# Half of the late adaLN weight tiles move from TensorE to VectorE in a streaming-encoder step

## The chip, the cores and the metric

One Trainium2 chip, all 8 cores. Each core runs the same program on its own share of the tokens (16 sample tokens and 64 prompt tokens of its own, and all 512 prompt tokens where keys and values are concerned); the cores don't talk to one another. The metric is the device time of the slowest core in microseconds.

## The reference, cut to what matters

One layer of a hybrid encoder. A condition vector c (two of them per core: the prompt's and the sample's) gives six modulation vectors; two are needed at once, four late. The rest of the layer is projections, two attentions, gates and an expert retrieval.

```python
def _adaln(c, w_ada, b_ada):
    h = jax.nn.silu(c) @ w_ada + b_ada          # (B, 2048) @ (2048, 12288)
    return jnp.split(h[:, None, :], 6, axis=-1)

sh1, sc1, g1, sh2, sc2, g2 = _adaln(c, w_ada, b_ada)
xm = _rmsnorm(x, norm_mix) * (1 + sc1) + sh1
fq, fk, fv, logf, bq, bk, bv, ga, gb = _mixer_inputs(xm, w_in, b_forget)   # xm @ w_in, cut up
ya = fox_fn(fq, fk, fv, logf); yb = band_fn(bq, bk, bv)
merged = sigmoid(ga) * (ya @ w_branch_fox) + sigmoid(gb) * (yb @ w_branch_band)
x = x + g1 * (merged @ w_out)
xf = _rmsnorm(x, norm_ffn) * (1 + sc2) + sh2
x = x + g2 * _peer(xf, ...)                     # product-key experts, gathered from memory
```

## The kernel before, in words

There are two stages. `mix_stage` covers everything up to the attention outputs and the gate rows; `tail_stage` covers branch, output and query products and the experts.

**The weight stream.** All weights of `mix_stage` and the first products of `tail_stage` come through one stream of 512 KB tiles (128 partitions x 1024 fp32), in an order planned ahead (`plan`), through a ring of `RAW` = 8 buffers (`weight_raw`). SyncE issues the loads (`WeightStream.load`, L163): the load of tile n waits until tile n-8 has been released. A tile is of one of two kinds. "whole" tiles are read by TensorE as they are and released when it has used them (`whole_used`). The others are split for an exact product in a faster format: ScalarE rounds the tile to `weight_hi` (L175), then POOL or VectorE subtracts it from the raw tile to get `weight_lo` (`subtract`, L186), which releases the raw buffer (`divided`). Only `SPLIT` = 3 pairs of hi and lo exist, so ScalarE rounds a tile when TensorE has finished the one three before it. `earlier_splits` moves a split tile ahead of at most 3 whole ones in the load order; `split_limits` says how far ahead of a step each engine rounds or subtracts.

**Who subtracts.** Tiles of keys and values ("kv", "part", "forget") are POOL's; tiles of the query heads ("head") and of the gates ("wide", 64 tiles) are VectorE's.

**The order.** `mix_schedule` writes out one list of steps by hand; every engine walks through that list in order and does its own part of each step. First come the 64 adaLN tiles that are needed at once (8 blocks of 8 tiles), with the first key/value parts between them. Then come 24 slots, each with two kv tiles, one or two head or wide tiles between and behind them, one or two steps of attention, and about 5 of the 128 late adaLN tiles in a run. What is left of the wide tiles (27) is done behind the last slot, three between any two of the last steps of attention; they are the "wide remainders".

**Late adaLN.** 16 blocks of 512 outputs, 8 tiles each, in 4 groups of 4 blocks (`NBLK`). `Ada.multiply_tile` (L238) multiplies the condition (128 features x 32 columns, two of them used) with 256 columns, on four column groups of the array, so that four partial sums lie in four quadrants of a bank. `Ada.copy` (L253) takes the finished bank to `ada_rows`. When a group has its four blocks, `Ada.join` (L279) adds the quadrants by a product with `add_pair`, and VectorE adds the bias (L289, `ada_late`); it is stored and read again in `tail_stage`.

**VectorE's other work in a slot.** It takes each finished pair of kv tiles out of PSUM (L1058 to L1060), copies v, probabilities and heads (L1076, L1080, L1048, L1050), and does the softmax (L942, L953, L955). All of it stands in the order of the list, so a VectorE step delays all VectorE steps behind it.

## Time and profile before

| | |
|---|---|
| time, 3 runs | 1530.77 us median (1529.1 to 1535.58) |
| profiled execution | 1529.33 us; span of its slowest core, core 4: 1527.5 us |
| spans of the 8 cores | 1510.0 to 1527.5 us, granted clock 0.928 (core 4) to 0.949 |
| busy over the span | PE 1320.1 us (86%), VectorE 582.5 us (38%), POOL 334.4 us (22%), ScalarE 245.4 us (16%) |
| PE busy in 40 slices, tenths | 6799899999999897999987989997669668677776 |
| DMA busy in 40 slices, tenths | 9999675687878676867798999999999999999996 |
| adaLN tiles on TensorE (L238) | 1536 matmul records for 192 tiles, 110.5 us busy |
| rounding, subtraction | ScalarE 162 x 1059 ns; VectorE 96 x 1294 ns; POOL 66 x 2448 ns |

Reading it: the slices are 38.2 us each. The 8 records of one adaLN tile are its four products in two passes each; the four column groups run side by side, so the busy time of a group of records is less than their number times their mean. The end of a matmul is modelled, so a busy PE is no measure of how full its pipeline is. DMA busy is the mean share over the core's 16 DMA engines.

### The profile page before, as it was taken

Reading aid. Unit: us, or ns where it says so; the run is one execution under the profiler, and the core shown is the slowest. Engines: PE = TensorE matmul, PEld = TensorE weight load, DVE = VectorE, ACT = ScalarE, POOL = GpSimd, SP = SyncE. Lnnn points to the kernel's source line nnn. Section 1 sums busy time; section 2 is a strip of 40 time slices with the busy share of each in tenths; the row PEclk is TensorE's granted clock in tenths of the full one; section 3 lists DMA queues with packets and bytes.
Section 4 is the critical chain, followed back from the end, with each engine's and each line's share of the span. In section 5 each row is a group of like instructions: output and inputs, shape, how many; then the busy total and the mean of one; then the engine's idle time right before and its main releaser. Section 6 shows DMA issues by size and latency. Waiting matters only on the chain. (4 is left out here: it accounts for less than half of the span.)

```text
span 1527.5 us, 19146 instructions; the slowest of 8 cores (1510.0 to 1527.5 us)
## 1 busy us (share of the span) xinstructions
PE 1320.1 (86%) x8122; PEld 862.4 (56%) x8122; DVE 582.5 (38%) x1182; ACT 245.4 (16%) x286; POOL 334.4 (22%) x249
## 2 busy tenths in 40 slices
PE   6799899999999897999987989997669668677776
PEld 4388787898989585788835333344214314323421
DVE  2253524232223132222355112347707805733721
ACT  2122322222222121222233100110000000000001
POOL 0233222122212221222100100022223233233321
PEclk9598787999999999999999999999989999989989
DMA  9999675687878676867798999999999999999996
GB/s 294 328 288 277 197 232 184 188 255 222 267 237 273 203 269 233 292 254 273 266 293 291 289 316 311 313 308 335 340 333 336 341 336 338 337 338 336 336 341 237
DMA packets 101837, 436.74 MB, mean 286 GB/s; under 512 B 15742, under 2 KB 16086, under 8 KB 79942
## 3 DMA queue, kind: packets, MB, share of 16 engines
q1 hardware_dynamic: 71128, 260.82, 52.7%
q0 software_dynamic: 23040, 167.78, 32.2%
q10 hardware_dynamic: 7584, 6.91, 1.6%
q8 instruction: 64, 1.05, 0.3%
q14 instruction: 21, 0.17, 0.0%
HBM read 432.13 MB, written 3.34 MB: 285 GB/s over the span
## 5 line engine op out<-in xcount | busy, mean ns | idle before, releaser
L346 PE MATMUL psum<-xm_split,weight_hi 128*128 128x264 f32 x1600 | 266.9, 289 | 1.2 <-POOL weight_lo L186 1.2
L186 POOL TENSOR_TENSOR weight_lo<-weight_raw,weight_hi 128x1024 fp32r<-128x1024 f32 x66 | 161.5, 2448 | 478.1 <-ACT weight_hi L175 478.0
L175 ACT ACTIVATE weight_hi<-weight_raw 128x1024 fp32r<-128x1024 f32 x162 | 171.2, 1059 | 525.6 <-PE psum L346 257.5
L346 PEld LDWEIGHTS psum<-xm_split,weight_hi 128*128 128x128 f32 x1600 | 225.5, 191 | 14.4 <-issue 10.1
L186 DVE TENSOR_TENSOR weight_lo<-weight_raw,weight_hi 128x1024 fp32r<-128x1024 f32 x96 | 123.8, 1294 | 234.6 <-ACT weight_hi L175 234.2
L1332 PE MATMUL psum<-token_hi,pick_tokens 128*128 128x512 f32 x320 | 143.5, 448 | 45.7 <-DVE hidden L1649 45.4
L1339 PE MATMUL psum<-expert_rows_low,group_weights 128*32 128x512 f32 x320 | 115.8, 676 | 61.7 <-DMA expert_rows_high<-in_expert_v,expert_index 34.8
L346 PE MATMUL psum<-xm_split,weight_lo 128*128 128x264 f32 x800 | 164.1, 287 | 0.0
L1339 PE MATMUL psum<-expert_rows_high,group_weights 128*32 128x512 f32 x320 | 118.5, 696 | 21.2 <-DMA expert_rows_high<-in_expert_v,expert_index 21.2
L238 PE MATMUL psum<-weight_raw,const_cond 128*32 128x256 f32 x1536 | 110.5, 422 | 22.1 <-DMA weight_raw<-in_w_ada 21.3
L1333 PE MATMUL psum<-token_lo,pick_tokens 128*128 128x512 f32 x320 | 126.1, 394 | 0.0
L346 PEld LDWEIGHTS psum<-xm_split,weight_lo 128*128 128x128 f32 x800 | 125.6, 191 | 0.0
L1332 PEld LDWEIGHTS psum<-token_hi,pick_tokens 128*128 128x128 f32 x320 | 59.9, 187 | 115.9 <-DVE hidden L1649 104.0
L1649 DVE CUSTOM_DVE_ANT_0 expert_rows_low<-expert_rows_low,psum 128x1024 f32<-128x1024 f32 x82 | 96.9, 1219 | 67.5 <-PE psum L1333 43.9
L1649 DVE CUSTOM_DVE_ANT_0 expert_rows_high<-expert_rows_high,psum 128x1024 f32<-128x1024 f32 x78 | 92.2, 1219 | 43.8 <-PE psum L1333 27.4
L1339 PEld LDWEIGHTS psum<-expert_rows_low,group_weights 128*32 128x32 f32 x320 | 27.2, 121 | 141.0 <-issue 141.0
L363 PE MATMUL psum<-xm_split,weight_hi 128*128 128x264 f32 x512 | 94.3, 312 | 5.9 <-POOL weight_lo L186 5.9
L1447 POOL DMA_INDIRECT expert_rows_low<-in_expert_u,expert_index x41 | 38.7, 944 | 254.2 <-DVEq L1639 157.8
L363 PEld LDWEIGHTS psum<-xm_split,weight_hi 128*128 128x128 f32 x512 | 81.1, 219 | 13.6 <-issue 6.9
L238 PEld LDWEIGHTS psum<-weight_raw,const_cond 128*32 128x32 f32 x1536 | 45.3, 115 | 69.9 <-DMA weight_raw<-in_w_ada 36.4
L1236 PE MATMUL psum<-weight_raw,mixer_out 128*80 128x512 f32 x128 | 59.2, 624 | 11.5 <-PEq L617 7.7
L1333 PEld LDWEIGHTS psum<-token_lo,pick_tokens 128*128 128x128 f32 x320 | 60.4, 189 | 8.3 <-issue 0.7
(238 smaller groups left out, 1482.7 us busy)
## 6 DMA issues: line engine op xcount, KB each, us to landing
weight_raw<-in_w_ada SPq DMA_DIRECT2D x192, 512.0 KB, 9.1
weight_raw<-in_w_wide SPq DMA_DIRECT2D x64, 512.0 KB, 8.5
weight_raw<-in_w_kv SPq DMA_DIRECT2D x48, 512.0 KB, 8.0
weight_raw<-in_w_heads SPq DMA_DIRECT2D x32, 512.0 KB, 7.5
weight_raw<-in_w_branch SPq DMA_DIRECT2D x32, 512.0 KB, 9.9
weight_raw<-in_w_out SPq DMA_DIRECT2D x32, 512.0 KB, 7.5
weight_raw<-in_w_peer_query SPq DMA_DIRECT2D x32, 512.0 KB, 5.6
weight_raw<-in_w_kv_first SPq DMA_DIRECT2D x16, 512.0 KB, 9.6
```

The costliest lines, as they stand in the source:

```text
L175: act.activation(self.hi[j % SPLIT][:], self.raw[:, n % RAW], ACT.Copy).then_inc(self.rounded, 1)
L186: eng.tensor_tensor(self.lo[j % SPLIT][:], self.raw[:, n % RAW], self.hi[j % SPLIT][:].bitcast(F32), ALU.subtract).then_inc(self.divided[w ...
L238: mm = pe.matmul(bank[q * QUAD:(q + 1) * QUAD, at], self.cond_act[:, step * 4 + q, :], w[:, q * NARROW:(q + 1) * NARROW], start=(step == 0 ...
L346: mm = pe.matmul(out[h][:, 0:HALF], w[:, at], x[:, chunk, h * HALF:(h + 1) * HALF], start=(chunk == 0 and j == 0), stop=(chunk == DC - 1 a ...
L363: mm = pe.matmul(out[h][:, 0:HALF], w[:, at], x[:, chunk, h * HALF:(h + 1) * HALF], start=(i == 0 and way == 0), stop=(i == CHUNKS - 1 and ...
L1236: mm = pe.matmul(out, x(chunk), w[:, kk * WIDE:(kk + 1) * WIDE], start=(chunk == 0), stop=(chunk == tiles * KPT - 1), skip_group_check=True)
L1332: pe.matmul(c.bank(b + q), lhs, x_hi[:, at], start=True, stop=False)
L1333: mm = pe.matmul(c.bank(b + q), lhs, x_lo[:, at], start=False, stop=True)
L1339: mm = pe.matmul(c.bank(b)[q * QUAD:(q + 1) * QUAD, :], wide_w[:, g, :], rows(n * per_block + PART + g)[:, blocks[b]], start=(n == 0 and g ...
L1447: pool.indirect_dma_start(out=rows(i), out_offset=None, in_=table, in_offset=bass.IndirectOffsetOnAxis(ap=idx_t[:, n, at:at + 1], axis=0)) ...
L1649: dve.tensor_tensor_reduce(out=rows(i)[:, at], in0=rows(i)[:, at], in1=c.bank(b, 2), scale=1.0, scalar=0.0, op0=ALU.mult, op1=ALU.add, acc ...
```

## The change

Three edits, and what they drag along.

1. **Late adaLN.** Of each group of 4 blocks, the last 2 are no longer TensorE's (`ON_PE` = 2): their 64 tiles get the new kind "sum". VectorE reads such a tile as it lies in the ring, [128 features, 2 chunks, 512 columns], and for each chunk and each of the two conditions multiplies it by the condition (one scalar per partition) and adds it to an accumulator of 128x512 in SBUF: four instructions per tile. It then releases the buffer (`sum_used`), for which SyncE waits. The partition sum is taken at the join, where each of the two blocks needs two products with `add_all` (a column of ones), which accumulate in its quadrant.
2. **Order.** TensorE's and VectorE's tiles alternate within a run of late adaLN tiles; a run stops at the end of a group.
3. **Wide tiles.** Every wide tile with an odd number (32 of 64, in the slots and in the remainders) is subtracted by POOL instead of VectorE.

For space, `x_rstd`, `prob` and `prob_t` share a buffer, `forget_past` lies in `sample_prob`, the forget rows in `value_or_pad`; two of the four `ada_rows` are now accumulators.

```diff
+    def sum_tile(self, dve, n, i):
+        g, q = divmod(n - ADA_FIRST, NBLK)
+        if i == 0 and g:
+            dve.wait_ge(*self.c.full_at[self.joined_slot[g - 1]])
+        w = self.ws.next_sum(dve)
+        for kk in range(KPT):
+            chunk, at = i * KPT + kk, slice(kk * WIDE, (kk + 1) * WIDE)
+            for cond in range(2):
+                acc, by = self.sums[q][cond][:], self.cond_act[:, chunk, cond:cond + 1]
+                if chunk == 0:
+                    op = dve.tensor_scalar(acc, w[:, at], by, None, ALU.mult)
+                else:
+                    dve.wait_ge(self.sum_step, self.steps - 1)
+                    op = dve.scalar_tensor_tensor(out=acc, in0=w[:, at], scalar=by, in1=acc, op0=ALU.mult, op1=ALU.add)
+                op.then_inc(self.sum_step, 1)
+                self.steps += 1
+        dve.wait_ge(self.sum_step, self.steps)
+        dve.sem_inc(self.ws.sum_used, 1)
...
     def join(self, pe, g):
-        pe.wait_ge(self.rows_ready, ADA_FIRST + (g + 1) * NBLK)
-        for q in range(NBLK):
-            mm = pe.matmul(a[q * QUAD:(q + 1) * QUAD, :], self.k["add_pair"][:], self.rows[q][:], start=True, stop=True,
-                           skip_group_check=True)
+        pe.wait_ge(self.rows_ready, ADA_FIRST + (g + 1) * ON_PE)
+        pe.wait_ge(self.sum_step, (g + 1) * (NBLK - ON_PE) * 2 * DC)
+        for cond in range(2):
+            for q in range(ON_PE if cond else 0, NBLK):
+                by, rows = (self.k["add_pair"], self.rows[q]) if q < ON_PE else (self.k["add_all"][:, cond * QUAD:(cond + 1) * QUAD],
+                                                                                 self.sums[q][cond])
+                mm = pe.matmul(a[q * QUAD:(q + 1) * QUAD, :], by[:], rows[:], start=(cond == 0), stop=(cond == 1 or q < ON_PE),
+                               skip_group_check=True)
...
     def load(self, sp, until):
-                if kind == "whole":
-                    sp.wait_ge(self.whole_used, self.count[before] + 1)
+                if kind in UNSPLIT:
+                    sp.wait_ge(self.whole_used if kind == "whole" else self.sum_used, self.count[before] + 1)
...
-    ada = [(n, i) for n in range(ADA_FIRST, ADA_BLOCKS) for i in range(WIDE_TILES)]
+    ada = [(ADA_FIRST + g * NBLK + pair + way, i) for g in range(LATE_GROUPS) for pair in range(ON_PE) for i in range(WIDE_TILES)
+           for way in (0, ON_PE)]
...
+            if step[0] == "wide" and step[2] % 2:
+                kind = "pool"
```

## Rows read from the trace of the kernel before

**Rows 1.** Busy time by engine in five stretches of the span; the first line names columns.
```profile
core 4: us, PE busy (x) PEld busy (x) DVE busy (x) ACT busy (x) POOL busy (x), PEclk, DMA share, GB/s
0.00:150.00 150.00, 124.10 (x1008) 93.32 (x1008) 53.39 (x93) 31.54 (x46) 33.84 (x20) 0.81 0.95 297
150.00:213.00 63.00, 57.10 (x405) 47.49 (x409) 29.74 (x47) 19.16 (x23) 17.75 (x8) 0.78 0.75 235
213.00:760.00 547.00, 527.92 (x4502) 455.76 (x4493) 158.72 (x276) 128.83 (x133) 127.02 (x55) 0.96 0.74 242
760.00:835.00 75.00, 65.02 (x368) 37.88 (x366) 44.07 (x55) 30.13 (x31) 0.00 (x0) 0.93 0.86 279
835.00:1527.50 692.50, 545.94 (x1848) 227.97 (x1848) 296.55 (x714) 35.71 (x55) 155.78 (x166) 0.94 0.97 323
```

**Rows 2.** The same stretches, L238 alone (PE busy, PEld busy, clock, DMA share, GB/s).
```profile
150.00:213.00 63.00, 7.87 (x108) 3.42 (x112) 0.78 0.75 235
213.00:760.00 547.00, 59.25 (x929) 27.52 (x920) 0.96 0.74 242
760.00:835.00 75.00, 2.80 (x48) 1.46 (x48) 0.93 0.86 279
```

**Rows 3.** Timeline of one slot: start us, duration us, engine, line, instruction.
```profile
441.78 0.17 DVE L1058 COPY kv_new<-psum 128x16 f32<-128x16 f32 x1 [5.28 <-PE psum L346]
...
461.79 0.17 DVE L1058 COPY kv_new<-psum 128x16 f32<-128x16 f32 x1 [5.29 <-PE psum L346]
...
462.66 1.29 DVE L1076 COPY cum_or_v_bias<-psum 128x512 f32<-128x512 f32 x2
...
464.27 2.37 PE L238 MATMUL psum<-weight_raw,const_cond 128*32 128x256 f32 x40
...
467.09 1.23 DVE L186 TENSOR_TENSOR weight_lo<-weight_raw,weight_hi 128x1024 fp32r<-128x1024 f32 x1 [1.58 <-ACT weight_hi L175]
...
475.58 1.78 DVE L186 TENSOR_TENSOR weight_lo<-weight_raw,weight_hi 128x1024 fp32r<-128x1024 f32 x1 [7.26 <-ACT weight_hi L175]
...
482.52 0.17 DVE L1058 COPY kv_new<-psum 128x16 f32<-128x16 f32 x1 [4.73 <-PE psum L346]
```

**Rows 4.** The four joins on TensorE, group of instructions from 200 to 860 us.
```profile
L279 PE MATMUL psum<-ada_rows,const_first 128*32 128x512 f32 x32 | 4.3, 604 | 0.9 <-DVE ada_rows L253 0.9
```

**Rows 5.** Groups of VectorE instructions: busy us, mean ns, idle before them.
```profile
L955 DVE TENSOR_SCALAR prob<-prob,stat 128x512 f32<-128x512 f32 x8 | 4.5, 562 | 0.3
...
L1050 DVE SCALAR_TENSOR_TENSOR q_t<-psum,q_small 128x80 f32<-128x80 f32 x16 | 3.9, 242 | 0.6
...
L289 DVE TENSOR_TENSOR ada_late<-ada_late,psum 128x512 f32<-128x512 f32 x4 | 2.8, 688 | 1.8 <-PE psum L279 1.8
...
L1553 DVE SCALAR_TENSOR_TENSOR x_norm<-x_norm,norm_cols,ada_rows 80x2048 f32<-80x2048 f32 x1 | 2.3, 2343 | 0.0
```

**Rows 6.** Timelines of VectorE and POOL where their subtractions meet.
```profile
334.48 2.38 POOL L186 TENSOR_TENSOR weight_lo<-weight_raw,weight_hi 128x1024 fp32r<-128x1024 f32 x1 [13.27 <-ACT weight_hi L175]
...
336.14 1.78 DVE L186 TENSOR_TENSOR weight_lo<-weight_raw,weight_hi 128x1024 fp32r<-128x1024 f32 x1 [7.37 <-ACT weight_hi L175]
...
541.31 1.22 DVE L186 TENSOR_TENSOR weight_lo<-weight_raw,weight_hi 128x1024 fp32r<-128x1024 f32 x1
541.43 3.36 POOL L186 TENSOR_TENSOR weight_lo<-weight_raw,weight_hi 128x1024 fp32r<-128x1024 f32 x1 [16.20 <-ACT weight_hi L175]
```

**Rows 7.** Waits of SyncE's queue and of TensorE, 213 to 760 (835) us: total, times, longest.
```profile
SPq L163 <- PE psum L238: 199.3, 33, 12.4
SPq L163 <- DVE weight_lo L186: 182.8, 57, 10.6
...
PE psum L238 <- DMA weight_raw<-in_w_ada: 6.0, 4, 3.1
...
PE psum L346 <- POOL weight_lo L186: 1.2, 3, 0.9
```

**Rows 8.** Waits from 760 to 835 us.
```profile
PEld psum L308 <- DVE gate_staged L1043: 5.7, 3, 2.9
```

More of the change, by code:

```diff
@@ L109, in full_slot @@
         return self.slot(u)
+UNSPLIT = ("whole", "sum")
 class WeightStream:
@@ L123, in __init__ @@
         self.divided = {who: c.sem(f"weight_divided_{who}") for who in ("pool", "dve")}
-        self.split_used, self.whole_used = c.sem("weight_split_used"), c.sem("weight_whole_used")
+        self.split_used, self.whole_used, self.sum_used = (c.sem(f"weight_{n}_used") for n in ("split", "whole", "sum"))
         self.count = []
         self.cut = []
-        seen = {"whole": 0, "split": 0, "pool": 0, "dve": 0}
+        seen = {"whole": 0, "sum": 0, "split": 0, "pool": 0, "dve": 0}
         for kind, _ in plan:
-            both = "whole" if kind == "whole" else "split"
+            both = kind if kind in UNSPLIT else "split"
             self.count.append(seen[both])
@@ L132, in __init__ @@
             seen[both] += 1
-            if kind != "whole":
+            if kind not in UNSPLIT:
                 seen[kind] += 1
-        self.split_at = [n for n, (kind, _) in enumerate(plan) if kind != "whole"]
+        self.split_at = [n for n, (kind, _) in enumerate(plan) if kind not in UNSPLIT]
+        self.sum_at = [n for n, (kind, _) in enumerate(plan) if kind == "sum"]
+        self.used_sum = 0
         self.whole_at = [n for n, (kind, _) in enumerate(plan) if kind == "whole"]
@@ L220, in __init__ @@
         self.cond_act = k["cond"]
-        self.rows = [c.sb(f"ada_rows{b}", [P, WIDE]) for b in range(NBLK)]
+        self.rows = [c.sb(f"ada_rows{b}", [P, WIDE]) for b in range(ON_PE)]
+        self.sum_step, self.steps = c.sem("ada_sum_step"), 0
         self.features = c.sb("ada_features", [P, ADA_FIRST * 4, 2])
-        self.late = c.sb("ada_late", [P, WIDE])
         self.dram = c.nc.dram_tensor("ada_pairs", [LATE_GROUPS, 2, D], F32, kind="Internal").ap()
@@ L227, in __init__, with take_sums @@
         self.turned_slot, self.joined_slot = {}, {}
+    def take_sums(self, tmp):
+        self.rows += [self.c.sb(f"ada_rows{b}", [P, WIDE], F32, tmp) for b in range(ON_PE, NBLK)]
+        self.sums = {q: [self.rows[q], self.c.sb(f"ada_sums{q}", [P, WIDE], F32, tmp)] for q in range(ON_PE, NBLK)}
+        self.late = self.c.sb("ada_late", [P, WIDE], F32, tmp)
+    def sum_tile(self, dve, n, i):
[16 more added lines that the diff above has]
+        dve.sem_inc(self.ws.sum_used, 1)
     def multiply_tile(self, pe, n, i):
+        n = self.turn_of(n)
         bank = self.c.bank(4 + n % 2)
@@ L400, in some_ada @@
     def some_ada(count):
-        for n, i in ada[:count]:
+        while count and ada:
+            n, i = ada.pop(0)
             steps.append(("ada", n, i))
+            count -= 1
             if i == WIDE_TILES - 1 and n % NBLK == NBLK - 1:
                 joins.append((n - ADA_FIRST) // NBLK)
-        del ada[:count]
+                return
     def some_wide(count):
@@ L462, in mix_schedule @@
     done = 2 * NBLK * WIDE_TILES - adas
-    first = (done + adas * sample // len(heavy)) // WIDE_TILES * WIDE_TILES - done
+    first = (done + adas * sample // len(heavy)) // (2 * WIDE_TILES) * (2 * WIDE_TILES) - done
     def ada_until(h):
@@ L520, in earlier_splits @@
         at = len(moved)
-        if tile[0] != "whole":
-            while at and len(moved) - at < AHEAD and moved[at - 1][0] == "whole" and passed[at - 1] < SPLIT - 1:
+        if tile[0] not in UNSPLIT:
+            while at and len(moved) - at < AHEAD and moved[at - 1][0] in UNSPLIT and passed[at - 1] < SPLIT - 1:
                 at -= 1
@@ L555, in mix_stage @@
         ws.take_split_tiles(tmp)
+        ada.take_sums(tmp)
         with ExitStack() as before:
@@ L765, in _ @@
                         pe.wait_ge(pad_ready, r + 1)
-                        pe.wait_ge(ada.rows_ready, sum(s[0] == "ada" for s in steps[:steps.index(step)]) // WIDE_TILES)
+                        pe.wait_ge(ada.rows_ready, sum(s[0] == "ada" and not by_dve(s) for s in steps[:steps.index(step)]) // WIDE_TILES)
                         pe.wait_ge(exped, place[step])
```

66 lines of the change are left out of this document (41 added, 25 removed).

## The prediction

> **What bounds the kernel now.** I first compared the cores: they differ by 17 us, the slowest is core 4, and its trace is the one read here. Then I cut its span into stages [rows 1]. Up to 150 us the DMA is 0.95 busy: the start waits for weights, and the change does nothing there. From 150 to 213 us nothing is full (PE 57.1 of 63 us, clock 0.78). From 213 to 760 us, the 24 slots, PE is busy 527.9 of 547 us while VectorE has 158.7, POOL 127.0 and the DMA 0.74: the slots are TensorE's. From 760 to 835 us, the wide remainders, PE has 65.0 of 75 us and VectorE 44.1: a mixture of short chains. From 835 us the DMA is 0.97 busy at 323 GB/s to the end, which means that the tail is set by bytes. It is not touched by the change, and begins when the mix stage ends. So the total moves by what the stretch from 150 to 835 us moves, one for one, and there the question is whether TensorE's list of work really gets shorter.
>
> The waits confirm it [rows 7]: in the slots PE waited 6.0 us for adaLN tiles and 1.2 us for POOL's lows; SyncE's queue, on the other hand, spent 199.3 us waiting for TensorE to free adaLN tiles and 182.8 us for VectorE's subtractions. The stream is held back by use, not by bandwidth: at 242 GB/s it runs well below the 323 GB/s of the tail.
>
> **The part that TensorE loses.** One run of 5 adaLN tiles is 40 records in 2.37 us at full clock [rows 3], 0.474 us a tile. Over the slots L238 is 59.25 us for 929 records, or 116 tiles, 0.51 us each; before them it is 7.87 us for 13.5 tiles, 0.58 each at the lower clock [rows 2]. Of the 128 late tiles 64 leave. About 58 leave the slots, 3 the stretch before, 3 the one behind (48 records there are 6 tiles, 0.47 each). By the run: 64 x 0.474 = 30.3 us. By the groups: 58 x 0.51 + 3 x 0.58 + 3 x 0.47 = 32.7 us. I take 31 off; the two ends are 30.3 and 32.7. Nothing covers this work, as PE is busy on both sides of it.
>
> **What the joins gain.** A join is 8 records; four are 4.3 us, 1.08 us each [rows 4], because four column groups run side by side. Now it is 12 records, the last four of them on two groups that must follow their own first products. At the least they cost the side-by-side pitch, (1.08 - 0.60)/7 = 0.07 us each, 0.3 us; at the most two passes in a row, 2 x 0.6 = 1.2 us. Four joins: 1.1 to 4.8 us; I take 2.4. The wait for VectorE's last sum is free: the join stands one slot later, behind two kv tiles (12 us).
>
> **What VectorE gains.** Four instructions of 128x512 per tile. No row shows this instruction at this shape. The same instruction takes 242 ns at 80 columns and 2343 ns at 2048, 1.07 ns a column, which gives 242 + 432 x 1.07 = 703 ns at 512; a two-input add at 128x512 is 688 ns, a multiplication by a scalar, as in the first chunk, 562 [rows 5]. Successive operations overlap a little: two copies of 0.69 take 1.29 [rows 3]. So 0.60 to 0.70 each, 2.4 to 2.8 a tile; the wait on the operation before the last costs nothing while one is in flight, the wait for the last one at the end of each tile some 0.1. I take 2.8 us a tile: 64 x 2.8 = 179 us. Against that 32 wide subtractions of 1.23 us leave (39 us), and the row copies of 8 blocks (5.5 us).
>
> Is it covered? A slot is the distance of two pair copies at L1058: 461.79 - 441.78 = 20.0 us and 482.52 - 461.79 = 20.7 us [rows 3]. VectorE is busy 158.7/24 = 6.6 us of it [rows 1]. With 2.5 sum tiles it is 6.6 + 7.0 = 13.6 us, and the new slot on TensorE is 20.3 - 1.2 = 19.1 us. In order: at 461.8 the pair's copies, v, one low, the head's rounding; then it waited 1.6 us and did the next low at 467.09; then nothing for 7.3 us until 475.58, and then 4.7 us until 482.5 [rows 3]. The sums fall into the 7.3 us hole and run over it by 0 to 1.5 us (2 or 3 tiles: 5.6 or 8.4 us); the low behind it is of the tile that TensorE wants only after 482.5, so it has 5 us more. Covered, with some 4 us to spare in a slot.
>
> **The collision with POOL.** Where POOL's subtraction ran from 334.48 to 336.86, VectorE's, begun at 336.14, took 1.78 and ended 1.06 after POOL's end; where VectorE began at 541.31, POOL's, begun 0.12 later, took 3.36 instead of 2.38, that is, 1.0 longer [rows 6]. The two don't run at the same time: the second waits for the first. The new scalar_tensor_tensor has two SBUF inputs like that subtraction. POOL had 55 operations in 24 slots [rows 1], 2.3 a slot, and gets one more in the last twelve, where wide tiles stand between the kv tiles. The sums take up a third of a slot, so one of the three would meet them by its place alone; I take one to one and a half, that is 2.4 to 3.6 us more for VectorE, which then has 16 to 17 us of a 19.1 us slot. Covered still, but thinly. It is the first thing to go wrong. The Trainium skill (SBUF — State Buffer, section "Who interferes with whom") has the rule: a VectorE instruction with two SBUF inputs contends with a GpSimd instruction that reads SBUF, and whichever issues second blocks for the whole of the other. By that rule this trace agrees (1.78 and 3.36 us). If every POOL subtraction of a slot met the sums by it, the slot would be the rival of the second kind below; if none did, this term would be nil.
>
> **The ring.** A sum tile is released by VectorE, up to 8 us after TensorE would have done it. SyncE, in order, then holds the loads behind it, splits among them. In the slot at 464 us all the five adaLN tiles were free by 466.6 and the eight loads behind them needed 8 x 512 KB at 323 GB/s = 13 us, to about 480; the next run of adaLN tiles comes at 485. Now the last of the five is free at about 474 to 477, two loads are left behind it, 3.3 us plus some 2 to start: 480 again. So the late release costs little, but the 5 us of slack is all there is; in the last slots, where wide tiles stand for heads, the slot is shorter and the stream goes nearer to its limit. From below this costs 0, from above one PE wait of 1 us in each slot, 24. I take 5 us for all waits that come back in the slots and in the stretch before (where VectorE also does the norm, 29.7 of 63 us, and three sum tiles are 8.4 us in it).
>
> **Wide tiles on POOL.** In the slots both engines have room, nothing. In the remainders VectorE gives up 13 or 14 subtractions of 1.23 us and POOL takes them at 2.4; by the collision a pair takes 3.6 instead of 2.5 us, 1.8 a tile, when one follows another; POOL in turn isn't behind the attention's waits. TensorE waited 5.7 us there for `gate_staged`, which stood behind VectorE's lows [rows 8]. From -5 (that wait gone) to +0.6 x 27/2 = +8. The stage takes 75 us for some 30 tiles, 2.5 each, so 1.8 is mostly under it. I take 0. The other edits of buffers add no instruction.
>
> **Sum.** -31 + 2.4 + 5 + 0 = -23.6 us. The profiled execution took 1529.3 us (span 1527.5 and 1.8 around it), so 1505.7 there; the median of the runs is 1.4 above it: 1507 us.
>
> **Rivals.**
> *Gain eaten by waits (25%).* The 1.2 us a slot come back as PE waiting for the stream or for a late copy: for it speaks that SyncE is already waiting on adaLN tiles most of all [rows 7] and that VectorE's spare time is 2 to 4 us; against it, that both have that slack on average. Of 29 us some 15 stay away: -29 + 15 = -14, 1517 us; up to all of it, 1531 us.
> *VectorE becomes the bound (16%).* The other side. If each of three POOL subtractions met the sums, VectorE would have 6.6 + 7.0 + 7.2 = 20.8 us and still wait some 1.5 us for TensorE's and ScalarE's handshakes (7 us are idle before copies now, most of it because TensorE is late). It decides from the point where this passes 20.3 us, today's slot. At 21.3 us the slots are 24 x 1.0 = 24 us longer, and with the joins 1557 us; at the point itself, 1533 us. Against it: the second POOL subtraction of a slot comes in the middle of a kv tile, where VectorE waits anyway.
> *All of it and more (11%).* No waits come back and the `gate_staged` wait goes: -32.7 + 1.1 - 5 = -36.6, 1494 us.
> *The forecast (48%),* with 1500 to 1514 us as its own range: -30 to -16.
>
> Under 0.5% (7.7 us) this kernel's runs can't tell a change from none. Faster, under 1523 us: the forecast 48, the last 11, and 12 of the first rival, whose middle is 1517 but whose spread reaches to 1531: 71%. Same, 1523 to 1538: the other 13 of it and 3 of the second, just past its point: 16%. Slower: the remaining 13 of the second, 13%. The range leaves out half of the case below the forecast (5%) and the 13% above: 1496 to 1536 us.
>
> **What the new profile would show.** L238 with 1024 records in all and some 31 us less between 150 and 835 us; 240 scalar_tensor_tensor of 128x512 and 16 multiplications by a scalar, each 0.65 to 0.75 us, more where POOL is at work; PE still over 93% busy in the slots, VectorE at 330 to 400 us there; SyncE waiting for VectorE's sums instead of L238; the tail at the same length. I would be wrong if the mean of the new instruction is above 1 us, if PE shows waits for `weight_raw` or for VectorE's copies above 20 us in the slots, or if the remainders grow by more than 8 us.

## The result, and the profile after

The changed kernel takes 1564.28 us (median of 5 runs, 1557.78 to 1618.86) where the kernel before took 1530.77; the ratio is 1.0189 with an interval of 1.0142 to 1.0236. In two of the five runs (1598.03 and 1618.86 us) the cores of one die ran at a lower clock, and the ratio leaves such runs out. By the ratio it is slower by some 29 us where I forecast 24 us less. That it is slower is clear; whether by more than 2% is not.

The slowest core of the profiled execution is core 6 (1556.8 us). To stay on one core I read core 4 here, whose span went from 1527.5 to 1546.4 us. Its start in the kernel before was long for a reason of its own (see the last section), so the loss behind the start is larger than that difference. First the stages, cut where core 4 now reaches the same copies; last column but two is the clock. The third stage, which the prediction calls the 24 slots, also holds the stretch ahead of the first slot's copy of its pair of kv tiles (at 282.9 us in the kernel before).

```profile
core 4: us, PE busy (x) PEld busy (x) DVE busy (x) ACT busy (x) POOL busy (x), PEclk, DMA share, GB/s
150.00:211.00 61.00, 52.27 (x393) 44.09 (x392) 42.98 (x52) 18.61 (x22) 27.29 (x12) 0.94 0.70 228
211.00:771.20 560.20, 507.29 (x3980) 437.69 (x3979) 343.08 (x482) 127.32 (x130) 166.44 (x69) 0.94 0.68 234
771.20:847.70 76.50, 61.35 (x349) 34.69 (x348) 40.71 (x52) 30.20 (x31) 35.24 (x14) 0.93 0.86 285
847.70:1546.40 698.70, 543.52 (x1848) 227.85 (x1848) 297.08 (x715) 35.70 (x55) 155.68 (x166) 0.94 0.96 321
```

Against [rows 1]: in the slots PE is busy 20.6 us less (507.3 for 527.9), and the stage is 13 us longer. PE was idle 19 us in it and is idle 53 us now: 34 us more waiting, where the prediction took 5 us. PE is busy 90.6% of it, not over 93%. VectorE, at 343 of 560 us, isn't full, nor is the DMA.

Next the groups over the whole span, on the slowest core (line, engine, operation, count; busy us, mean ns; idle before and its releaser).

```profile
L278 PE MATMUL psum<-weight_raw,const_cond 128*32 128x256 f32 x1024 | 80.6, 426 | 38.8 <-DMA weight_raw<-in_w_ada 38.7
L262 DVE SCALAR_TENSOR_TENSOR ada_rows<-weight_raw,const_cond,ada_rows 128x512 f32<-128x512 f32 x120 | 120.9, 1008 | 6.4 <-DVE ada_sums L262 6.4
L262 DVE SCALAR_TENSOR_TENSOR ada_sums<-weight_raw,const_cond,ada_sums 128x512 f32<-128x512 f32 x120 | 109.5, 912 | 0.0
```

The adaLN products went from 1536 records in 110.5 us to 1024 in 80.6: 29.9 us less, though on two different cores (79.5 us on core 4, 31.0 less). The new instruction costs 0.75 us alone; its means are 1008 and 912 ns because some of them collide with POOL's subtractions (numbers in the account of the prediction). Then the waits of the slots, core 4, which answer to [rows 7] (total, times, longest).

```profile
SPq L169 <- DVEq L266: 247.9, 58, 15.0
SPq L169 <- PE psum L278: 71.4, 12, 10.7
...
PE psum L278 <- DMA weight_raw<-in_w_ada: 17.7, 9, 4.1
PE psum L731 <- DVE kv_pair L1062: 11.7, 1, 11.7
PE psum L391 <- POOL weight_lo L192: 9.4, 7, 3.7
PE psum L831 <- ACT rstd_or_prob L951: 6.1, 1, 6.1
```

ScalarE's waits for kv tiles, before and after, core 4:

```profile
ACT weight_hi L175 <- DMA weight_raw<-in_w_kv: 43.4, 19, 14.2
...
ACT weight_hi L181 <- DMA weight_raw<-in_w_kv: 132.0, 24, 16.1
```

L266 is the release of a sum tile. SyncE waits 248 us for it, ScalarE waits 132.0 us for kv tiles to arrive (43.4 before), and PE now waits for adaLN tiles (6.0 before), for POOL's lows of kv tiles (1.2 before), and once for 11.7 us in front of L731.

To see where the time went I marked in each core's trace the copy of each slot's pair of kv tiles and the copies of the gate rows, and took the mean of the eight cores of the one profiled execution. Slot n ends with the copy of its pair, so "slots 2-6" runs from the first pair's copy to the sixth's. The "last run and join" goes from the 24th pair's copy to the fifth gate copy: the last run of late adaLN tiles and, in most versions, the join of group 3 (groups count from 0). The stretches add up to the mean span.

```
                     start  slots  slot  slots  slot  slots  last run   rest of     tail
                      to 1   2-6    7    8-12    13   14-24  and join  remainders
before               273.6  101.2  18.6   97.9  21.0  237.2    15.8      54.5      697.2
after                278.6   93.5  24.3   95.2  23.9  257.6    25.8      50.8      699.1
sums_alone           279.4   93.4  25.2   95.5  22.4  253.8    25.3      49.3      696.0
sums_from_const      278.8   93.5  25.7   91.8  18.3  252.2    25.2      49.7      697.8
sums_half_work       276.0   93.5  25.4   93.2  18.6  248.5    21.6      50.2      697.7
order_only           274.1   97.4  23.5   96.2  19.1  249.1    15.8      55.2      696.2
wholes_first         279.6   93.5  21.1   91.7  19.3  245.5    26.0      49.6      697.7
capped_join_later    279.0   93.5  19.7   97.0  21.8  251.2    26.1      53.6      698.3
all_mended           271.0   93.0  19.8   92.2  19.2  243.1    25.9      54.8      700.6
spread_end           270.8   93.0  19.8   92.2  19.2  243.2    16.3      63.6      697.5
two_groups_mended    271.9   93.0  20.3   92.2  19.2  243.8    22.1      51.9      696.2
two_groups_even      277.4  105.4  17.6  100.6  22.0  235.8    16.0      54.5      697.7
pool_alone           277.2  102.8  18.6   97.9  21.3  237.6    14.9      54.8      697.7
spread_end_pool      274.0   93.1  20.0   92.2  20.2  240.1    16.5      66.5      696.6
```

The gain is there: slots 2 to 6 are 7.7 us shorter, and the tail is about as long as before (+1.9). But five places are longer: the start (+5), slot 7 (+5.7), slot 13 (+2.9), slots 14 to 24 (+20.4), the last join (+10). The experiments ask what each of them is.

A caution on the stretches: the new order rule also moves tiles from one stretch to another. By the two lists of steps, slots 2 to 6 held 24 late tiles and now hold 18, slots 8 to 12 held 24 and hold 20, slots 14 to 24 held 50 and hold 58. `order_only` below has this order with all tiles on TensorE, and slots 2 to 6 take 97.4 us in it. So 3.8 of the 7.7 us are work that stands later now, and 3.9 us, 0.8 a slot, are what the nine tiles gave that left TensorE (9 x 0.474 = 4.3 us by the prediction's price).

### The profile page after: what moved, and what is told of

Read it like the earlier page. It is cut to its first block and busy times, and to the rows that moved or that the text cites. A ratio compares the mean times of both kernels' runs of the same rounds, so it can differ in the third digit from the quotient of the medians.

```text
span 1556.8 us, 18512 instructions; the slowest of 8 cores (1540.3 to 1556.8 us)
## 1 busy us (share of the span) xinstructions
PE 1290.4 (83%) x7626; PEld 843.3 (54%) x7626; DVE 768.1 (49%) x1398; ACT 245.4 (16%) x286; POOL 417.9 (27%) x281
## 5 line engine op out<-in xcount | busy, mean ns | idle before, releaser
L192 POOL TENSOR_TENSOR weight_lo<-weight_raw,weight_hi 128x1024 fp32r<-128x1024 f32 x98 | 244.4, 2498 | 514.5 <-ACT weight_hi L181 514.5
L391 PE MATMUL psum<-xm_split,weight_lo 128*128 128x264 f32 x800 | 167.8, 292 | 0.0
L1394 PE MATMUL psum<-expert_rows_low,group_weights 128*32 128x512 f32 x320 | 112.0, 657 | 63.7 <-DMA expert_rows_high<-in_expert_v,expert_index 32.5
L1394 PE MATMUL psum<-expert_rows_high,group_weights 128*32 128x512 f32 x320 | 112.6, 662 | 23.7 <-DMA expert_rows_high<-in_expert_v,expert_index 23.6
L391 PEld LDWEIGHTS psum<-xm_split,weight_lo 128*128 128x128 f32 x800 | 129.1, 196 | 0.0
L192 DVE TENSOR_TENSOR weight_lo<-weight_raw,weight_hi 128x1024 fp32r<-128x1024 f32 x64 | 89.2, 1395 | 78.5 <-ACT weight_hi L181 76.3
L262 DVE SCALAR_TENSOR_TENSOR ada_rows<-weight_raw,const_cond,ada_rows 128x512 f32<-128x512 f32 x120 | 120.9, 1008 | 6.4 <-DVE ada_sums L262 6.4
L1704 DVE CUSTOM_DVE_ANT_0 expert_rows_high<-expert_rows_high,psum 128x1024 f32<-128x1024 f32 x78 | 92.2, 1219 | 43.9 <-PE psum L1388 25.2
L278 PE MATMUL psum<-weight_raw,const_cond 128*32 128x256 f32 x1024 | 80.6, 426 | 38.8 <-DMA weight_raw<-in_w_ada 38.7
L262 DVE SCALAR_TENSOR_TENSOR ada_sums<-weight_raw,const_cond,ada_sums 128x512 f32<-128x512 f32 x120 | 109.5, 912 | 0.0
```

What stands on the lines that cost most here:

```text
L192: eng.tensor_tensor(self.lo[j % SPLIT][:], self.raw[:, n % RAW], self.hi[j % SPLIT][:].bitcast(F32), ALU.subtract).then_inc(self.divided[w ...
L262: op = dve.scalar_tensor_tensor(out=acc, in0=w[:, at], scalar=by, in1=acc, op0=ALU.mult, op1=ALU.add)
L278: mm = pe.matmul(bank[q * QUAD:(q + 1) * QUAD, at], self.cond_act[:, step * 4 + q, :], w[:, q * NARROW:(q + 1) * NARROW], start=(step == 0 ...
L391: mm = pe.matmul(out[h][:, 0:HALF], w[:, at], x[:, chunk, h * HALF:(h + 1) * HALF], start=(chunk == 0 and j == 0), stop=(chunk == DC - 1 a ...
L1394: mm = pe.matmul(c.bank(b)[q * QUAD:(q + 1) * QUAD, :], wide_w[:, g, :], rows(n * per_block + PART + g)[:, blocks[b]], start=(n == 0 and g ...
L1704: dve.tensor_tensor_reduce(out=rows(i)[:, at], in0=rows(i)[:, at], in1=c.bank(b, 2), scale=1.0, scalar=0.0, op0=ALU.mult, op1=ALU.add, acc ...
```

## The experiments

My theory after the traces: the loss isn't VectorE's work as such, but which tile stands behind which. Its parts are (a) a sum tile holds its ring buffer until VectorE has come to it, and a kv tile is loaded into that buffer; (b) the new order rule makes runs of 7 and 8 adaLN tiles, a whole ring; (c) sums stand in VectorE's list ahead of a copy for which TensorE waits; (d) nothing lies between the last sums and the last join. The rivals are VectorE's time with the collision with POOL, which the prediction called the first thing to go wrong, and POOL's wide tiles (edit 3).

The kernel before was timed again beside each round of variants, and its median moved between 1526.6 and 1535.1 us from round to round. So the ratios are to be compared, and not the medians of different rounds.

**One part at a time, and VectorE's time.**

`sums_alone` is the change without edit 3; `pool_alone` is the kernel before with edit 3 and nothing else:

```diff
+            if step[0] == "wide" and step[2] % 2:
+                kind = "pool"
```

> The change without its third edit: all wide tiles are subtracted by VectorE again, the sums stay. Three theories for the 25 us that core 4 lost in slots 13 to 24 (at slot 12 it was 14.6 us ahead of the kernel before, at slot 24 it was 11.4 us behind). O, the odd wide tiles on POOL: they bring a low of 2.4 instead of 1.2 us and more collisions just there. Then this kernel takes 1508 to 1520 us and stays ahead to slot 24. R, the ring: sum tiles are released late and hold the loads, and V, VectorE's own time: its copies and lows come late. By R or V the loss in slots 13 to 24 stays, 1545 to 1565 us; by V it grows, as VectorE gets 39 us of subtractions back.

> The kernel before with the third edit alone: odd wide tiles are subtracted by POOL. By O: 1540 to 1560 us, the loss lies in slots 13 to 24 and the remainders. By R or V: within 4 us of the kernel before (1527 to 1535), since nothing holds the ring and VectorE has less to do.

Measured: `sums_alone` 1560.6 us, ratio 1.0179 (1.0125 to 1.0234); `pool_alone` 1534.25 us, 1.0006 (0.9971 to 1.004). Both fell where theories R and V put them. The loss is in edits 1 and 2, and the third, priced at 0, costs nothing that these runs can tell. All variants below are without it where nothing else is said.

`sums_from_const` gives the buffer back as soon as VectorE comes to the tile, ahead of its four instructions, and lets VectorE do the same instructions on a constant; it leaves the weights out of half the late modulation. `sums_half_work` leaves out the second chunk of each sum tile, so two instructions a tile instead of four.

```diff
-        w = self.ws.next_sum(dve)
+        self.ws.next_sum(dve)
+        dve.sem_inc(self.ws.sum_used, 1)
+        w = self.cond_act.rearrange("p i q -> p (i q)")
...
-        dve.sem_inc(self.ws.sum_used, 1)
```

```diff
-        for kk in range(KPT):
+        for kk in range(1):
```

> As sums_alone, but VectorE releases a sum tile as soon as it has landed and reads a constant of the same shape (the condition, 128x512) in its place; the late modulation of these blocks is thus not what it should be, the work is of the same kind, number and duration. It takes the ring out and leaves VectorE's time in. By R: 1505 to 1515 us, and SyncE's wait for VectorE's sums, 234.6 us in the change, falls by far. By V: the same as sums_alone within 5 us. By O: the same as sums_alone.

> As sums_alone, but of each sum tile only the first of its two chunks is multiplied and added (2 instructions instead of 4); the other chunk is left out of the result. By R or V a sum tile is held and costs half as long, about 1.4 us, and the time goes at least half of the way from sums_alone to the 1507 us that TensorE's list alone would give: under 1530 us. By O: no more than 5 us below sums_alone.

Measured: `sums_from_const` 1548.12 us, 1.0059 (1.0025 to 1.0093); `sums_half_work` 1540.68 us median of four (1535.68 the lowest) beside 1535.06 for the kernel before, with too few runs for a ratio. Both missed: the first lies between what R and what V forecast, the second is not under 1530 us. With all of VectorE's work and an earlier release, 12 of the 18 thousandths are gone by the timed runs; in the one profiled execution of each the mean span falls less, by 7.2 us of the 23.1 (1540.2, 1533.0, 1517.1 before). So the release counts, and VectorE's time alone can't be the loss. It is no full cure, as the release still waits for VectorE's turn: for its copies, its lows and the sums ahead of it. SyncE's wait for that release falls only from 241.8 to 151.0 us (core 4, 211 to 772 us). Slots 8 to 13 are mended by it (110.1 us for 117.9), slots 14 to 24 hardly (252.2 for 253.8). And slot 7 stays at 25.7 us and the last join at 25.2 in it; slot 7 doesn't care for half the work either (25.4). That one is something else.

**The order rule without any sums.** `order_only` has the change's buffers and its rule that a run ends with its group (and that a slot's count of tiles is made up in pairs), but every late tile is TensorE's again.

```diff
+SUM_GROUPS = 0
...
+def on_pe(g):
+    return ON_PE if g < SUM_GROUPS else NBLK
```

> The changed kernel's program with no group on VectorE and no wide tile on POOL: what is left of the change is its buffers and the rule that a run of late adaLN tiles ends with its group, so that the run after a join is 7 or 8 tiles long. If these long runs alone overfill the ring of 8 (they stood in slots 7 and 21, each 7 us longer in all four kernels with the rule), this kernel is 5 to 14 us slower than the kernel before. If they cost only because VectorE is the one that empties them, it is within 3 us of it.

Measured: 1551.31 us, 1.012 (0.9962 to 1.0277). The interval is too wide to call the whole; the mean span of the profiled execution is 9.5 us above the kernel before (1526.6 for 1517.1). The slots can be read: slot 7 is 23.5 us for 18.6, and slot 21 26.9 for 18.8, with not one sum in the kernel. Slots 14 to 24 together have +11.9 of the change's +20.4, of which 8 more tiles explain 3.8 us (8 x 0.474, an estimate). Slot 21 on core 4 (670.2 to 696.1), first SyncE's issues, then TensorE's last two tiles of the run, then the clock:

```profile
665.42 11.74 SPq L180 DMA_DIRECT2D weight_raw<-in_w_ada  x3
677.21 0.43 SPq L180 DMA_DIRECT2D weight_raw<-in_w_kv  x1
...
678.98 0.64 PE L289 MATMUL psum<-weight_raw,const_cond 128*32 128x256 f32 x8 [1.69 <-DMA weight_raw<-in_w_ada]
680.57 1.08 PE L289 MATMUL psum<-weight_raw,const_cond 128*32 128x256 f32 x8 [0.95 <-DMA weight_raw<-in_w_ada]
```

```profile
670.20:678.00 7.80, 7.09 (x79) 4.15 (x78) 2.97 (x6) 1.06 (x1) 1.66 (x2) 1.00 0.22 73
678.00:684.00 6.00, 4.07 (x27) 2.78 (x28) 0.69 (x1) 1.06 (x1) 0.89 (x1) 0.72 0.99 375
```

The run is eight tiles long, `a20.0` to `a20.7`, and the load order puts a kv tile and a wide tile between its fifth and its sixth. As the ring has eight buffers, the run's last two tiles take the buffers of its first two: they can't be loaded before TensorE has begun the run at 674.5. For 7.8 us the DMA stands at 0.22; then TensorE waits 1.7 and 1.0 us for those two tiles. The slot's next kv tile was rounded before the run, so the kv chain isn't what TensorE waits for here. On all eight cores the waits of slot 7 (2.1 us in the mean) and of slot 21 (3.6) are for adaLN tiles alone, and in `sums_alone` slot 7 waits for them alone too (2.8). The rest of slot 21's +8.1 us is three tiles more, the join, which now stands in this slot (1.07 us), and the lower clock behind the waits. The kernel before had runs of at most 6.

**Who stands first in a run.** `wholes_first` is `sums_alone` with TensorE's tiles of a run ahead of VectorE's; the tiles, the instructions and the runs are the same.

```diff
+        steps.extend(sorted(run, key=lambda step: step[1] % NBLK >= ON_PE))
```

> As sums_alone (all wide tiles on VectorE), but within each run of late adaLN tiles TensorE's tiles stand first and VectorE's behind them, in the steps and so in the ring. Theory R in its sharper form: a kv tile's load waits for the first tiles of the run eight places before it, and an alternating run makes it wait for a sum (2.9 us) and not for a product (0.5 us). By R the slots with wide tiles between the kv tiles (13 to 24) win back a good part: 1540 us or less, 8 to 20 us below sums_alone. If only VectorE's total time or its place in the list counts (V), the order within a run changes nothing: within 4 us of sums_alone (1556 to 1564).

Measured: 1542.16 us, 1.0084 (1.0039 to 1.013), against 1.0179. The mean span falls from 1540.2 to 1523.9, twice what `sums_from_const` gave, and with the instructions untouched; the timed runs don't tell the two apart (1.0084 and 1.0059, the intervals overlap). What it mends is seen in slot 19 of `sums_alone`, core 4 (642.2 to 664.3, 22.1 us; 17.8 before): VectorE's first tile, SyncE, ScalarE and POOL.

```profile
645.42 0.74 DVE L262 SCALAR_TENSOR_TENSOR ada_rows<-weight_raw,const_cond,ada_rows 128x512 f32<-128x512 f32 x1
...
647.40 0.74 DVE L262 SCALAR_TENSOR_TENSOR ada_sums<-weight_raw,const_cond,ada_sums 128x512 f32<-128x512 f32 x1
...
648.23 0.33 SPq L169 DMA_DIRECT2D weight_raw<-in_w_kv  x1
...
653.02 1.06 ACT L181 ACTIVATE weight_hi<-weight_raw 128x1024 fp32r<-128x1024 f32 x1 [9.70 <-DMA weight_raw<-in_w_kv]
...
654.16 2.35 POOL L192 TENSOR_TENSOR weight_lo<-weight_raw,weight_hi 128x1024 fp32r<-128x1024 f32 x1 [10.67 <-ACT weight_hi L181]
```

```profile
PE psum L391 <- POOL weight_lo L192: 3.2, 1, 3.2
```

Until 645.4 VectorE has copies and a low to do (from 642.21). Its first sum tile is free at 648.2; only then is the kv tile issued which takes that buffer. It needs 4.8 us to be loaded and seen, 1.1 to be rounded, 2.4 to be subtracted: TensorE waits 3.2 us. Had a tile of TensorE's stood first, the buffer would have been free after 0.5 us. In `wholes_first` slot 19 is 18.0 us in the mean (21.8 in `sums_alone`), slot 16 20.7 (24.6).

One slot gets worse. Slot 18 has two wide tiles behind its run, both lows are VectorE's, and three sums in a row now stand ahead of them. It takes 25.4 us (23.7 in `sums_alone`, 20.9 before), with this wait on core 4 of `wholes_first`:

```profile
PE psum L353 <- DVE weight_lo L192: 4.7, 1, 4.7
```

**Long runs and the last join.** `capped_join_later` is `sums_alone` with at most 6 adaLN tiles in a run and the last join three steps later.

```diff
+        more = min(6, ada_until(h) - (adas - len(ada))) if i == NARROW_TILES - 1 else 0
```

> As sums_alone, but no run of late adaLN tiles has more than 6, and the last join stands three steps later, behind the first wide remainders. By the segments of the trace the two runs of 7 and 8 cost 6 us each in slots 7 and 21, and TensorE's wait for the last sums at the last join 9 us. If these are what they look like, 12 to 20 us below sums_alone: 1540 to 1550 us. If the lost time is only VectorE's total, it comes out elsewhere: within 4 us of sums_alone.

Measured: 1557.01 us, 1.0116 (1.0001 to 1.0232). The 12 to 20 us did not come: the mean span is that of `sums_alone` (1540.3 and 1540.2). Slot 7 falls from 25.2 to 19.7 us and slot 21 from 25.7 to 20.5, as theory (b) has it, but slot 8, which gets a fifth tile, grows from 18.6 to 22.1, and the stretch behind the last run by 4.3 us. The last run and join don't move (26.1), though the last run has grown from six tiles to eight by the cap. In the change it waits for the last sums:

```profile
PE psum L324 <- DVE ada_sums L262: 10.1, 1, 10.1
```

Put off by three steps, TensorE waits for VectorE's lows of the wide remainders instead, which stand behind the same sums (core 4 of `capped_join_later`):

```profile
PE psum L353 <- DVE weight_lo L192: 7.3, 1, 7.3
```

So (d) was half right: three tiles of VectorE's work, four with the cap, stand at a place where TensorE has too little of its own, and putting off the join doesn't hide them.

**All mends together.** `all_mended` has the cap, wholes first, the later join, and no sum tile between `forget` and `forget_turn`, the step that transposes the forget rows on TensorE:

```diff
+    ada[:NBLK * WIDE_TILES] = [turns[way].pop(0) for way in "aSaSaSaaaaSaSS" + "SS" + "aS" * 8]
```

> As capped_join_later with the order of wholes_first, and without sums between the forget projection and the part behind it, where TensorE waited 11.7 us for VectorE. If the losses are local chains and add up, all of them together give 25 to 40 us over sums_alone: 1520 to 1535 us, no slower than the kernel before, still above the 1507 us of TensorE's list. If VectorE's total is the bound, it stays above 1550 us.

Measured: 1525.58 us, 0.9964 (0.9927 to 1.0002), as forecast: the loss is gone, the gain isn't there. The start falls from 279 to 271 us. There the kernel before (core 2), `sums_alone` and `all_mended` (core 4 of each) have this wait of TensorE:

```profile
PE psum L678 <- DVE kv_pair L1009: 5.6, 1, 5.6
```

```profile
PE psum L731 <- DVE kv_pair L1062: 11.7, 1, 11.7
```

```profile
PE psum L739 <- DVE kv_pair L1070: 3.3, 1, 3.3
```

On core 4 of the kernel before it was 2.3 us, but that core came there late (last section); core 2, which didn't, is the one to compare. `forget_turn` waits for the copy of the key/value part in front of it, and VectorE had two sum tiles and a low behind them to do ahead of that copy: (c).

`spread_end` deals the last four sum tiles out among the wide remainders, one at a time; `spread_end_pool` is that with edit 3.

```diff
+    ada.sort(key=lambda t: t[0] % NBLK >= ON_PE)
+    some_ada(sum(t[0] % NBLK < ON_PE for t in ada))
...
+        some_ada(1)
```

> As all_mended, but the last four sum tiles stand one by one between the last steps of attention, and the last join behind them. In all_mended the stretch from the last pair copy to the fifth gate copy still takes 25.9 us against 15.8 of the kernel before, although the join is gone from it: three or four sums stand ahead of the lows of the wide remainders in VectorE's list, 9 to 12 us, and TensorE has nothing but wide tiles left. If that is the cause, this stretch goes back to 16 to 19 us, and what follows gets 0 to 4 us longer: 5 to 10 us below all_mended, ratio 0.990 to 0.994. If the stretch is bound by the ring or the DMA, which has 286 to 292 GB/s there, it is the same as all_mended (0.996).

> As spread_end, with the third edit of the change: odd wide tiles on POOL. With the runs in order VectorE's lows stand behind three sums in the slots 16 to 24, and TensorE waited 4.8 us for one in slot 18. If those lows are what is left, POOL takes half of them off and this is 3 to 8 us below spread_end; if POOL's 2.4 us and its collisions with the sums weigh as much, it is within 3 us of it, as it was in the kernel before (1.0006).

Measured: 1526.64 us, 0.9978 (0.9944 to 1.0013), and 1532.18 us, 1.0009 (0.9973 to 1.0044). The last run is back at 16.3 us, but the rest of the remainders goes from 54.8 to 63.6, where I had taken 0 to 4 us: a miss, the time only moves. Edit 3 gave no gain in the time either, though it did help where its expectation looked: slot 18 is 22.9 us for 25.6, slots 14 to 24 240.1 for 243.2. Slot 13 (+1.0) and the rest of the remainders (+2.9) took that back, and the start was 3.2 us longer in the profiled execution.

**Sums only in the head slots.** `two_groups_mended` is `all_mended` with sums in groups 0 and 1 only, that is up to slot 13 (32 tiles instead of 64), and the join at its old place.

```diff
+SUM_GROUPS = 2
...
+    ada += [(n, i) for n in range(ADA_FIRST + SUM_GROUPS * NBLK, ADA_BLOCKS) for i in range(WIDE_TILES)]
```

> All_mended with sums in the first two groups only: 32 tiles on VectorE, in the slots with heads, all of groups 3 and 4 on TensorE, with their runs of at most 6. By the segments of all_mended the slots up to 12 are 15.3 us shorter than before; the slots 13 to 24 (243.1 against 237.2) and the remainders (25.9 against 15.8) are where sums cost more than they save. If so, slots 13 to 24 are back at 235 to 240 us, the remainders at 16, and the whole is 12 to 17 us below the kernel before: ratio 0.989 to 0.992. If the run rule costs as much there without sums (order_only had 249.1), it stays at 0.996 or above.

Measured: 1522.58 us, 0.9963 (0.9935 to 0.9991). It is the one version whose interval leaves out the kernel before, by 0.1 to 0.65%, where I had forecast about 1%. But slots 14 to 24 hold no sums any more and still take 243.8 us. Most of these slots have six adaLN tiles instead of five, 56 in all instead of 50, since the rule of pairs and the shorter runs of the head push tiles back. `two_groups_even` tests that: the old count and the old runs from group 2 on.

```diff
-                return
+                if joins[-1] + 1 < SUM_GROUPS:
+                    break
...
-    first = (done + adas * sample // len(heavy)) // (2 * WIDE_TILES) * (2 * WIDE_TILES) - done
+    first = (done + adas * sample // len(heavy)) // WIDE_TILES * WIDE_TILES - done
```

> As two_groups_mended (sums for the groups of slots 1 to 13 alone, nothing between the forget turn and the kv tile, wholes first), but from slot 14 on the order of the tiles is again that of the kernel before: five tiles a slot, runs that go on over a join. If what is left of the loss comes from the order rule (a run that ends with its group, and the count of tiles of a slot rounded up to a pair of wide ones, which makes six in a slot), the stretch of slots 14 to 24 goes from 243.8 back to about 237 us and the last run with its join from 22.1 to about 16, while the head keeps its gain: 14 to 20 us below before, ratio 0.987 to 0.991. If those stretches are long for another reason (the ring's phase, the sums of the head handing their time back later), the ratio stays at about 0.996 and the stretch 14 to 24 at about 243.

Measured: 1534.53 us, 1.0008 (0.998 to 1.0035). The stretches at the end did what was expected: 235.8 us in slots 14 to 24, 16.0 in the last run. The total did not, since the head lost its gain: slots 2 to 6 went from 93.0 to 105.4, slots 8 to 12 from 92.2 to 100.6. I had not seen that the tiles which the end loses come back in the head, where slots 2 to 6 now hold 24 late tiles instead of 18 and some runs have three sums. Slots 4 and 11 alone make 15.4 us of it. Slot 4 on core 2 shows what the third one does (317.4 to 344.8 us; VectorE, then TensorE, then the stretches with the clock last but two):

```profile
321.01 0.74 DVE L273 SCALAR_TENSOR_TENSOR ada_rows<-weight_raw,const_cond,ada_rows 128x512 f32<-128x512 f32 x1
...
328.24 2.86 DVE L273 SCALAR_TENSOR_TENSOR ada_rows<-weight_raw,const_cond,ada_rows 128x512 f32<-128x512 f32 x1
331.03 0.74 DVE L273 SCALAR_TENSOR_TENSOR ada_sums<-weight_raw,const_cond,ada_sums 128x512 f32<-128x512 f32 x1
331.91 2.36 DVE L203 TENSOR_TENSOR weight_lo<-weight_raw,weight_hi 128x1024 fp32r<-128x1024 f32 x2
...
333.19 0.50 PE L377 MATMUL psum<-xm_split,weight_hi 128*128 128x160 f32 x1 [4.50 <-DVE weight_lo L203]
```

```profile
325.00:327.20 2.20, 2.20 (x22) 2.20 (x20) 1.99 (x4) 0.12 (x1) 0.00 (x0) 1.00 0.89 320
327.20:331.80 4.60, 1.49 (x14) 1.37 (x13) 4.57 (x4) 1.99 (x2) 2.34 (x1) 0.91 1.02 306
331.80:334.00 2.20, 0.81 (x4) 0.81 (x5) 2.09 (x2) 0.00 (x0) 0.00 (x0) 0.50 0.71 220
334.00:336.00 2.00, 2.00 (x11) 2.00 (x11) 0.27 (x1) 0.00 (x0) 0.00 (x0) 0.50 0.97 367
336.00:338.00 2.00, 2.00 (x10) 2.00 (x11) 0.48 (x2) 1.06 (x1) 0.00 (x0) 0.50 1.00 334
338.00:340.00 2.00, 2.00 (x11) 2.00 (x10) 0.00 (x0) 0.00 (x0) 1.94 (x1) 0.50 0.79 279
340.00:344.80 4.80, 4.80 (x37) 4.80 (x36) 0.00 (x0) 0.00 (x0) 0.43 (x1) 0.88 0.02 9
```

Three sums and one collision keep VectorE from 321.0 to 331.8 us. The lows of two head tiles stand behind them; TensorE has used up what it had at 328.7 and waits 4.5 us. In the wait the granted clock goes from 1.00 to 0.50, from 2.4 to 1.2 GHz, and stays there for some 7 us after TensorE has gone on. With two tiles of each engine in the run ahead of it the same slot is 19.4 us in the mean of `two_groups_mended`; here it is 27.3. A wait of 4.5 us has cost 8. Slot 11, of the same make, is 26.9 for 19.4. It isn't the three sums by themselves: slot 9 has three too, but one head tile behind them instead of two, and takes 18.2 us, as in `two_groups_mended` with two sums. What costs is three sums ahead of two lows of VectorE's, as in slot 18 of `wholes_first`. An order that keeps three sums out of the slots with two head or wide tiles I haven't tried.

## Why the prediction was wrong

- **What bounds the kernel: right for the kernel before.** TensorE's list sets the slots and the tail keeps its length (697.2 before, 696.0 to 700.6 in all the others). In slots 2 to 6, where nothing else went wrong, the tiles that left TensorE took their price with them (3.9 us for nine tiles). Behind them the list no longer sets the time, as TensorE is idle 34 us more.
- **TensorE's part: right.** -31 forecast, -30.1 measured on core 4 between 150 us and the end of the remainders (69.9 to 39.8).
- **The joins: undersized.** 2.4 us forecast; their products are 9.4 us on core 4 for 4.3 before, +5.1, just above my upper bound of 4.8. "The wait for VectorE's last sum is free" was wrong for the last join, which has no slot behind it: 10.1 us of waiting, +10 in the stretch.
- **VectorE's price and cover in the mean: right.** 0.75 us an instruction, 343 us busy in the slots (330 to 400 forecast). The collisions came as often as taken: 35 of 256 instructions on core 4 took over 1 us, 66 us beyond their 0.75 in all; 28 of them are in the slots, 1.2 a slot. I took that for the first thing to go wrong. It wasn't: `sums_from_const` and `wholes_first` have as many instructions, with more of them hit (27 and 26 on core 4, for 21 in `sums_alone`), and are left with a third and a half of the loss. The rule of the Trainium skill (SBUF — State Buffer, section "Who interferes with whom"), that the one which issues second blocks for the whole of the other, agrees with this trace: each of the 35 overlaps an operation of POOL's that began before it. What a collision costs the kernel depends on what stands behind it.
- **The ring: the step that failed.** I put all waits that come back at 5 us; in the slots of core 4 they came to 34 us. My reason was that the next run of adaLN tiles came 5 us after the loads were done. The right measure was the kv tile, which isn't used as it lands but goes through load, rounding and POOL's subtraction first, 8.3 us in slot 19. The tile eight places ahead of it was the first of a run, and the change made it VectorE's in many runs. Putting TensorE's first took the ratio from 1.0179 to 1.0084.
- **A term that isn't in the sum.** I gave edit 2 no price. Its two side rules, that a run ends with its group and that a slot's tiles come in pairs, made runs of 7 and 8 and slots of 6. Alone they cost 4.9 us in slot 7 and 11.9 in slots 14 to 24 (`order_only`), more than half of what those stretches lost. Part of that is only moved there from the slots before; over the whole span the rules cost 9.5 us, which leaves 13.6 of the 23.1 us of `sums_alone` for the sums themselves (mean spans of one execution each).
- **The stretch before the slots.** It was in the same 5 us. I saw 8.4 us of sums in it but not that `forget_turn` waits for a copy behind two of them. It cost 6.1 us of waiting (5.6 to 11.7 on core 2), and 8 us of the start came back when no sums stood there.
- **Wide tiles on POOL: right at 0,** 1.0006.
- **My own signs of being wrong.** Two of three came: the new instruction's mean is 1.008 us for half of them, and PE's waits for `weight_raw` (17.7, 2.5 and 2.5) and for VectorE's copy (11.7) are above 20 us in the slots of core 4. The remainders grew by less than 8 us (6.3, mean of the cores).

So the mechanism was half the rival "gain eaten by waits", but I held it to at most the gain itself. The waits come to more than the gain, as a late release lengthens a chain (load, round, subtract) that has no slack, as the long runs add waits that have nothing to do with sums, and as the clock adds to each wait. The other-side rival, VectorE as the bound, named a time near the truth for the wrong reason.

What stays open: how the +20.4 of slots 14 to 24 divides exactly. By the runs 8.3 go with the order within a run (253.8 to 245.5), 8 with the count of tiles and the order rule (243.8 to 235.8, six tiles fewer), and with all mends slot 18 still has 4.8 us too many (25.7 for 20.9), but they weren't undone one after the other from the change itself. The table rests on one profiled execution of each version.

## What to carry to other kernels

When work moves to an engine that is idle on average, don't compare totals; follow the buffer that it holds. In a ring that is loaded in order, ask for each moved tile which tile takes its place, how long that one's chain to first use is, and put the fast releaser where the next load is the urgent one. Price the scheduling rule that comes with a change as an edit of its own: print the runs that it makes, compare the longest with the ring, and count the tiles of each stretch before calling a stretch faster. And look for the copies behind the new work on its engine, above all at the ends, where there is no next slot to hide in.

## What the runs showed of the hardware

A wait of TensorE is dearer than its length. Behind a gap of 4.5 us the granted clock was 0.50 (1.2 GHz) for another 7 us. In slot 21 of `order_only` it was 0.72 over 678 to 684 us, in which TensorE was busy 4.1 of 6 us.

The start has two lengths that no edit sets. In the kernel before cores 4 and 5 reached slot 1 at 282.7 us and the six others at 270.6; the clock of 150 to 205 us was 0.77 on core 4 and 0.94 on core 2. From 150 to 160 us TensorE was busy throughout on both, with 0.81 on core 4 and 1.00 on core 2. In twelve of the fourteen profiled executions one or two pairs of neighbouring cores (0 and 1, 2 and 3, 4 and 5, or 6 and 7) reach slot 1 some 9 to 14 us after the others, and not always the same pair; in `pool_alone`, which has no sums, it is two pairs, and its start is 277.2. In `two_groups_even` the clock of 150 to 205 us is 0.77 on cores 2 and 4 alike, and its start is long by 5.5 us against `two_groups_mended`, though the order is the same up to slot 1. As the time is that of the slowest core, such a pair of cores can hide or feign some 10 us in one execution; differences between the first columns of the table above are to be read with that in mind. What triggers it I haven't found.
